# One decoder layer on eight cores: the last norm, residual and output with tokens on the partitions, and the down projection's sums in two PSUM banks

### What is the reference?

```python
def rmsnorm(x, w):
    y = x * lax.rsqrt(jnp.mean(x * x, axis=-1, keepdims=True) + EPS)
    return y * w

def decoder_layer(x, st, ...):               # D_MODEL 2048, D_FF 5632, float32
    u = rmsnorm(x, norm_pre_mix)
    mo, new_st = mixer(u, st, w_in, ..., w_out)
    x = x + rmsnorm(mo, norm_post_mix)
    u = rmsnorm(x, norm_pre_ffn)
    g, up = split(u @ w_gate_up)             # (2048, 2 x 5632)
    f = (silu(g) * up) @ w_down              # (5632, 2048)
    x = x + rmsnorm(f, norm_post_ffn)        # the change is here
    return x, new_st
```

### What was edited?

The tail works on rows. Bank 4 takes output columns 0 to 1023 (the first 512 on partitions 0 to 35, the next on 64 to 99) and bank 5 columns 1024 to 2047. After FFN units 5 and 9, sixteen matmuls each against the identity bring the residual `x1` and the norm's weights to rows in the same two banks, and ScalarE and VectorE copy them to `x1_rows` and `w_rows`, after which VectorE clears the partitions between the two sides. Behind the last unit ScalarE squares each bank with a running sum, two matmuls against `sel` add up and pair the sides, and Ln and Exp of one column give the scale. VectorE multiplies each bank by the weights, then by the scale with the residual added. Four stores, two from SyncE and two from ScalarE, write `y` as rows. The constant `sel` is widened to 100 columns, and the host no longer turns the output. Blank lines and plain uses of `sel` are left out.

```diff
...
     cols["group"] = np.stack([group == g for g in range(2)], 1) * 1.0
-    cols["sel"] = ((j[:, None] % LO) == np.arange(HQ)[None, :]) * 1.0
+    pair = np.arange(LO + HQ) % LO
+    cols["sel"] = (((j[:, None] % LO) == pair[None, :]) & (pair[None, :] < HQ)) * 1.0
     at, out, n = {}, [], 0
...
         f_ = lambda name, shape, dt=F32: sb(name, shape, dt, f_ctx)
-        y_rows = f_("y_rows", [OWN, D])
+        rows_c = ExitStack()
+        y_rows = sb("y_rows", [OWN, D], F32, rows_c)
+        rows_c.close()
+        x1_rows, w_rows = f_("x1_rows", [LO + OWN, 2, 512]), f_("w_rows", [LO + OWN, 2, 512])
         u2 = f_("u2", [P, KT, OWN])
...
         zr, sums, sums2 = f_("zr", [P, OWN]), f_("sums", [P, 2, OWN]), f_("sums2", [P, LO + OWN])
+        y_sum, y_sq = f_("y_sum", [LO + OWN, 2]), f_("y_sq", [LO + OWN, 512])
         fe, fa, fh = f_("fe", [P, 4, OWN]), f_("fa", [P, 4, OWN]), f_("fh", [P, H_ST, 4, OWN])
...
         f_pe = Steps(sem("f_pe"), "sel")
-        e_bank = Steps(sem("e_bank"), "b0 b1 b2 b3")
-        e_act = Steps(sem("e_act"), "rows0 rows2 sq0 sq1 ln r")
-        e_dve = Steps(sem("e_dve"), "rows1 rows3 suma zwa sumb zwb zra ya zrb yb")
-        e_pe = Steps(sem("e_pe"), "sel0 sel1 sel2 sel3 ss")
+        r_pe = Steps(sem("r_pe"), "x w")
+        r_pool = Steps(sem("r_pool"), "x gap")
+        r_act = Steps(sem("r_act"), "x w")
+        r_dve = Steps(sem("r_dve"), "x w gap")
+        e_bank = Steps(sem("e_bank"), "b0 b1")
+        e_act = Steps(sem("e_act"), "sq0 sq1 ln r")
+        e_dve = Steps(sem("e_dve"), "fw0 fw1 y0 y1")
+        e_pe = Steps(sem("e_pe"), "ss")
...
         spread = lambda t, n: t.unsqueeze(1).to_broadcast([P, n, OWN])
+
+        ROWS_OF = {6: ("x", x1_rows), 10: ("w", w_rows)}
...
-            for n, name in enumerate("ab"):
-                need(sp, (e_dve, 0, "y" + name))
-                sp.dma_start(O["y_t"][:, 8 * n:8 * n + 8, :], zw[:, 8 * n:8 * n + 8, :]).then_inc(y_stored, 16)
+            for n in range(2):
+                need(sp, (e_dve, 0, f"y{n}"))
+                sp.dma_start(O["y"][:, 1024 * n:1024 * n + 512], x1_rows[side(0), n, :]).then_inc(y_stored, 16)
             sp.wait_ge(stored, 16 * 2)
-            sp.wait_ge(y_stored, 16 * 2)
+            sp.wait_ge(y_stored, 16 * 4)
...
             pool.dma_start(O["conv"], conv_out[:, :, :, :]).then_inc(stored, 16)
+            pool.wait_ge(ffn_pads, 1)
+            need(pool, (o_pe, 0, "sel3"))
+            pool.memset(x1_rows[QUAD:LO, :, :], 0.0).then_inc(*r_pool.step("x"))
+            need(pool, (r_pool, 0, "x"))
+            pool.memset(w_rows[QUAD:LO, :, :], 0.0).then_inc(*r_pool.step("gap"))
...
                     o("r2", r_ffn[rows, :], r_ffn[rows, :], ACT.Exp, scale=-0.5)
+                if i in ROWS_OF:
+                    name, dst = ROWS_OF[i]
+                    runner(r_act, 0)(name, dst[side(0), :, :], psum[side(0), 4:6, :], ACT.Copy, (r_pe, 0, name), (r_pool, 0, "gap"), dep=False)
                 if kind == "gu" and j == 7:
...
             e = runner(e_act, 0)
-            squares_of_rows(e, 4, 0, e_pe)
-            e("ln", zr[:, :], psum[:, 2, 0:OWN], ACT.Ln, (e_pe, 0, "ss"), scale=1.0 / KT, bias=eps)
-            e("r", zr[:, :], zr[:, :], ACT.Exp, scale=-0.5)
+            rows = slice(0, LO + OWN)
+            for n in range(2):
+                e(f"sq{n}", y_sq[:, :], psum[rows, 4 + n, :], ACT.Square, (e_bank, 0, f"b{n}"), accum_out=y_sum[:, n:n + 1])
+            e("ln", r_ffn[rows, :], psum[rows, 0, 0:1], ACT.Ln, (e_pe, 0, "ss"), scale=1.0 / D, bias=eps_c[rows, 0:1])
+            e("r", r_ffn[rows, :], r_ffn[rows, :], ACT.Exp, scale=-0.5)
+            for n in range(2):
+                need(act, (e_dve, 0, f"y{n}"))
+                act.dma_start(O["y"][:, 1024 * n + 512:1024 * n + 1024], x1_rows[side(1), n, :]).then_inc(y_stored, 16)
...
                     if j == 0:
-                        need(pe, (f_dve, g, "h"))
+                        need(pe, (f_dve, g, "h"), (r_act, 0, "w"), (r_dve, 0, "gap"))
                     for n in range(4):
...
                             pe.wait_ge(*arrival(u, n))
-                        ins = own_tokens(n, 4 + n, fh[:, g % H_ST, j, :], u, 512 * n, g == 0 and j == 0, u == UNITS - 1)
-                        if u == UNITS - 1:
-                            ins.then_inc(*e_bank.step(f"b{n}"))
+                        ins = own_tokens(n, 4 + n // 2, fh[:, g % H_ST, j, :], u, 512 * n, g == 0 and j == 0, u == UNITS - 1)
+                        if u == UNITS - 1 and n % 2:
+                            ins.then_inc(*e_bank.step(f"b{n // 2}"))
                 if u < UNITS - 1:
...
                     mm(psum[0:LO + OWN, 6, 0:1], sums2[:, :], mean[:, 0:1]).then_inc(*o_pe.step("ss2"))
+                if i + 1 in ROWS_OF:
+                    name = ROWS_OF[i + 1][0]
+                    need(pe, (o_dve, 0, "xb"), (r_act, 0, "x") if name == "w" else (r_pe, -1, "x"), (r_dve, 0, "x") if name == "w" else (r_pe, -1, "x"))
+                    for k in range(KT):
+                        a = x1[:, k, :] if name == "x" else norms[:, 3 * KT + k:3 * KT + k + 1].to_broadcast([P, OWN])
+                        ins = mm(psum[side(k // 4), 4 + k // 8, (k % 4) * P:(k % 4) * P + P], a, ident)
+                    ins.then_inc(*r_pe.step(name))
                 if i in HIDDEN_AFTER:
                     hidden(HIDDEN_AFTER[i])
-            for n in range(4):
-                to_channels(n, 0, e_pe, e_act, e_dve)
-            mean_square(2, e_pe, e_dve)
+            need(pe, (e_act, 0, "sq1"))
+            for n in range(2):
+                ins = mm(psum[0:LO + OWN, 0, 0:1], C("sel")[0:LO + OWN, 0:LO + OWN], y_sum[:, n:n + 1], n == 0, n == 1)
+            ins.then_inc(*e_pe.step("ss"))
...
                 u = U_FF + i
+                if i in ROWS_OF:
+                    name, dst = ROWS_OF[i]
+                    s = runner(r_dve, 0)
+                    need(dve, (r_pe, 0, name), (r_pool, 0, "gap"))
+                    s(name, copy, dst[side(1), :, :], psum[side(1), 4:6, :], dep=False)
+                    if name == "w":
+                        need(dve, (r_act, 0, "w"))
+                        s("gap", dve.memset, psum[QUAD:LO, 4:6, :], 0.0, dep=True)
                 if kind == "gu" and j == 7:
...
             e = runner(e_dve, 0)
-            for n in (1, 3):
-                need(dve, (e_bank, 0, f"b{n}"))
-                e(f"rows{n}", copy, y_rows[:, 512 * n:512 * n + 512], psum[side(n), 4 + n, :], dep=False)
-            squares_and_weights(e, e_act, 0, 3)
+            rows = slice(0, LO + OWN)
+            for n in range(2):
+                need(dve, (e_act, 0, f"sq{n}"), (r_act, 0, "w"))
+                e(f"fw{n}", tt, w_rows[:, n, :], psum[rows, 4 + n, :], w_rows[:, n, :], ALU.mult, dep=False)
             need(dve, (e_act, 0, "r"))
-            for n, name in enumerate("ab"):
-                e("zr" + name, tt, half(zw, n), half(zw, n), half_tile(zr), ALU.mult, dep=False)
-                e("y" + name, tt, half(zw, n), half(zw, n), half(x1, n), ALU.add)
-
-
-OUTPUTS = {"y_t": (P, KT, OWN), "states": (P, H, CNS), "p_states": (P, H, CNS), "conv": (P, 3, H, 2 * HALO), "m": (H, 2)}
+            for n in range(2):
+                e(f"y{n}", stt, x1_rows[:, n, :], w_rows[:, n, :], r_ffn[rows, :], x1_rows[:, n, :], ALU.mult, ALU.add, dep=n == 0)
+
+
+OUTPUTS = {"y": (OWN, D), "states": (P, H, CNS), "p_states": (P, H, CNS), "conv": (P, 3, H, 2 * HALO), "m": (H, 2)}
...
```

More of the change, by code:

```diff
@@ L800, in squares_of_rows @@
                 for n in (0, 2):
-                    need(act, (e_bank if rows_at else o_bank, 0, f"b{n}"))
+                    need(act, (o_bank, 0, f"b{n}"))
                     s(f"rows{n}", y_rows[:, 512 * n:512 * n + 512], psum[side(n), rows_at + n, :], ACT.Copy, dep=False)
@@ L1222, in _ @@
             dve.wait_ge(const_in, 16)
-            a("selr", tt, sel_r[:, :], C("sel", LO + HQ), r_all[0:LO + HQ, TU - HQ:TU], ALU.mult, dep=False)
+            a("selr", tt, sel_r[:, :], C("sel", LO + HQ)[:, 0:HQ], r_all[0:LO + HQ, TU - HQ:TU], ALU.mult, dep=False)
             def take(h, i):
@@ L1568, in put_together @@
 def put_together(results):
-    y = [r["y_t"].transpose(1, 0, 2).reshape(D, OWN).T for r in results]
+    y = [r["y"] for r in results]
     C = lambda s: s[:, :, 0:P].transpose(1, 0, 2)
```

### What does the profiler show before the change?

The page is one execution under the profiler, slowest core; times in us unless marked ns, Lnnn a source line. Parts: engine busy times, 40 slices in busy tenths (PEclk is TensorE's granted clock), DMA queues, the critical chain, the costliest instruction groups (busy, mean ns, idle before and its releaser), DMA issues.

```text
span 850.0 us, 11392 instructions; the slowest of 8 cores (843.9 to 850.0 us)
## 1 busy us (share of the span) xinstructions
PE 720.0 (85%) x4472; PEld 435.3 (51%) x4472; DVE 283.6 (33%) x723; ACT 222.9 (26%) x570; POOL 40.2 (5%) x113
## 2 busy tenths in 40 slices
PE   5998999999999999999988899975666676575676
PEld 4786987879788787969444433311111111111112
DVE  6873574645557464655141300000000000000002
ACT  6543443635344363443221110000000000000001
POOL 1030010101001010100000000000000000000000
PEclk9998999999999999999999799999999999999998
DMA  9999855563645546365699999999999999999994
GB/s 274 347 301 344 248 172 204 152 259 109 204 160 171 201 153 258 106 228 191 214 327 341 328 333 344 346 347 330 339 347 345 327 337 350 343 337 337 344 348 166
DMA packets 34522, 231.85 MB, mean 273 GB/s; under 512 B 4653, under 2 KB 5045, under 8 KB 7333
## 3 DMA queue, kind: packets, MB, share of 16 engines
q1 hardware_dynamic: 33013, 227.43, 77.7%
q0 software_dynamic: 1312, 3.65, 2.9%
q10 hardware_dynamic: 144, 0.04, 0.0%
HBM read 228.62 MB, written 2.49 MB: 272 GB/s over the span
## 4 chain that ended last, share of the span: by engine, by line
PE 49%; DMA 41%; ACT 5%; DVE 3%; issue 2%; SPq 0%; ACTq 0%; DVEq 0%
PE psum L841 30%; DMA raw<-in_w_gate_up 24%; DMA raw<-in_w_down 8%; PE psum L845 7%; PE psum L847 6%; PE psum L846 6%; DMA raw<-in_w_in 4%; DMA raw_states<-in_w_down 4%; ACT sg L619 2%; ACT whi L441 1%; DMA x_t<-in_x_t 1%; DVE dec L1187 0%; DVE kn L1187 0%; PE psum L965 0%; PE psum L1069 0%
## 5 line engine op out<-in xcount | busy, mean ns | idle before, releaser
L841 PE MATMUL psum<-raw,u 128*36 128x512 f32 x656 | 155.1, 606 | 63.1 <-DMA raw<-in_w_gate_up 59.0
L845 PE MATMUL psum<-u_hl,whi 128*128 128x276 f32 x512 | 162.1, 317 | 1.4 <-DVE wlo L447 1.4
L847 PE MATMUL psum<-u_hl,wlo 128*128 128x276 f32 x512 | 149.1, 291 | 0.0
L846 PE MATMUL psum<-u_hl,whi 128*128 128x276 f32 x512 | 148.9, 291 | 0.0
L841 PEld LDWEIGHTS psum<-raw,u 128*36 128x36 f32 x656 | 35.3, 114 | 179.7 <-DMA raw<-in_w_gate_up 107.9
L845 PEld LDWEIGHTS psum<-u_hl,whi 128*128 128x128 f32 x512 | 97.8, 191 | 11.0 <-issue 8.4
L846 PEld LDWEIGHTS psum<-u_hl,whi 128*128 128x128 f32 x512 | 97.8, 191 | 0.0
L847 PEld LDWEIGHTS psum<-u_hl,wlo 128*128 128x128 f32 x512 | 97.4, 190 | 0.0
L841 PE MATMUL psum<-raw,fh 128*36 128x512 f32 x304 | 73.2, 608 | 24.2 <-DMA raw<-in_w_down 24.2
L1187 DVE TENSOR_SCALAR gu_rows<-psum,r_ffn 36x512 f32<-36x512 f32 x11 | 8.3, 756 | 241.5 <-PE psum L841 241.5
L447 DVE TENSOR_TENSOR wlo<-raw,whi 128x1024 fp32r<-128x1024 f32 x64 | 80.2, 1259 | 7.6 <-ACT whi L441 7.5
(11 more groups left out here) (252 smaller groups left out, 752.3 us busy)
## 6 DMA issues: line engine op xcount, KB each, us to landing
raw<-in_w_gate_up SPq DMA_DIRECT2D x82, 1024.0 KB, 32.9
raw<-in_w_in SPq DMA_DIRECT2D x64, 1024.0 KB, 7.2
raw<-in_w_down SPq DMA_DIRECT2D x37, 1024.0 KB, 32.8
raw<-in_w_out SPq DMA_DIRECT2D x16, 1024.0 KB, 6.6
raw_states<-in_w_down SPq DMA_DIRECT2D x6, 1024.0 KB, 32.7
raw_states<-in_w_gate_up SPq DMA_DIRECT2D x6, 1024.0 KB, 33.6
x_t<-in_x_t SPq DMA_DIRECT2D x4, 552.0 KB, 8.5
bcast<-gate_rows POOLq DMA_DIRECT2D x7, 202.5 KB, 6.3
```

What stands on the lines that cost most here:

```text
L841: return pe.matmul(out, a, b, start=start, stop=stop, skip_group_check=True)
L845: pe.matmul(out, w_high, u_hl[:, k, 0, :], start=start, stop=False)
L846: pe.matmul(out, w_high, u_hl[:, k, 1, :], start=False, stop=False)
L847: return pe.matmul(out, w_low, u_hl[:, k, 0, :], start=False, stop=stop)
```

### What were the times without the change?

| | before |
|---|---|
| time, median of 3 runs | 851.51 us (850.98 to 851.73) |
| span of the profiled execution, slowest core (5) | 850.0 us |
| spans of the eight cores | 843.9 to 850.0 us |
| TensorE busy | 720.0 us (85%) |
| VectorE busy | 283.6 us (33%) |
| ScalarE busy | 222.9 us (26%) |
| DMA, mean over the span | 273 GB/s |

### What was predicted before the run?

The prediction took the weight stream to bound the kernel up to the last matmul, then a dependent chain cut from 7.75 to 3.3 us, all else 0: 851.5 - 4.4 = 847.1 us, 8 times in 10 between 846.1 and 848.6.

### What happened to the run time?

New time over old: 0.9953, so close to no change.

| | before | after |
|---|---|---|
| time, median of 5 runs | 851.17 us (850.98 to 851.73) | 847.71 us, the undisturbed ones 846.1 to 848.66 |
| ratio after / before | | 0.9953, 95% interval 0.9939 to 0.9967 |
| span of the profiled execution, slowest core | 850.0 us (core 5) | 845.3 us (core 6) |
| last weight matmul to last VectorE operation, eight cores | 7.71 to 8.93, mean 7.99 us | 3.27 to 3.29, mean 3.28 us |
| from there to the span's end, eight cores | 2.23 to 2.34, mean 2.29 us | 2.69 to 3.02, mean 2.91 us |

The profiled execution of the kernel after took 847.71 us. One of its five runs, in which the cores of one die ran at a lower clock, is left out of the ratio. The ratio is worth 4.0 us (1 - 0.9953, times 851.17), with 2.8 to 5.2 us in the interval, and puts the kernel after at 847.2 us: faster by 0.5%, and clear of the noise.

A forecast was written before the change was run, and what follows sets the result against it.

The forecast's parts named there:

- Up to the last matmul the weight stream bounds the kernel, and behind it a dependent chain follows.: End of the down projection: its last two units wait for weights until 839.91 us, then a dependent tail of 7.75 us.
- The new chain takes 3.3 us: Tail after the change: square 0.69, two matmuls 0.45, Ln and Exp 0.52, two VectorE operations 1.50, gaps 0.15 us.
- 68 partitions for the square: Tail's square of 68x512: expected to take 0.59 us like the 36x512 copy, plus 0.10 for reading the accumulator.
- The old chain takes 7.75 us: Tail before the change: from the last matmul's end at 839.91 to the last VectorE operation's end at 847.66 us.
- The stores take about 2.3 us, as their size is the same: Behind the last VectorE operation: stores keep their size and take about 2.3 us, against 2.34 before.
- What is added during the FFN costs nothing: FFN stage: 32 matmuls for residual and weight rows, with copies, given 0 since queued loads cover a few microseconds of TensorE.
- Sums in shared banks do not run one after the other: Down projection: two column halves writing one bank ran before at 8 matmuls in 1.92 us, no slower than separate banks.
- The forecast's strongest way to slower: Down projection: serial shared-bank sums make units 3.6 us, not 1.9, adding 8 us: 855.5 us; chance of slower 0.03.
- 4.4 forecast: Whole tail: 3.3 us of chain against 7.75, so 4.4 us less.

### Why was the prediction right, and which of its terms were off?

The change moves the last norm, the residual and the output of one decoder layer from channels on the partitions to tokens on the partitions, with the rows of residual and norm weights made ready during the FFN and the down projection's sums in two PSUM banks. Forecast were 847.1 us, between 846.1 and 848.6; measured were 847.71 in the median of all five runs and 847.2 by the ratio, 0.9953 (0.9939 to 0.9967), against 851.17 before.

**The main cause** is that the turn to channels is gone from behind the last weights. Before, the row copies and 32 dependent small matmuls stood 3.7 us between the last weight matmul and the second square; after, 0.05 us. With the turn alone put back into the new tail the kernel took 855.3 us where the kernel before, run beside it, took 855.81, ratio 0.9997 (0.9984 to 1.0010): no gain was left. Its computing behind the last weights was 4.3 us longer in the mean of the cores (7.55 against 3.28), of 4.7 us that the change takes away there; the other 0.4 us is offset by stores that take 0.6 us longer. With the whole old tail put back and all else kept the ratio was 1.0000 (0.9991 to 1.0009): nothing but the tail gives anything that can be measured.

Point by point:

- *Up to the last matmul the weight stream bounds the kernel, and behind it a dependent chain follows.* Held. In both kernels the last sixteen records wait for the load of their weights and take 3.63 us.
- *The new chain takes 3.3 us: a square with its accumulator, two matmuls, Ln, Exp and two VectorE operations.* Measured 3.27 to 3.29 us on all eight cores. The terms on the slowest were 0.68 (forecast 0.69), 0.51 (0.45), 0.46 (0.52) and 1.42 (1.50), with gaps of 0.22 (0.15). The forecast wrote 68 partitions for the square, the kernel has 100; the time is that of 36 (0.60 us against 0.59), so nothing hung on it.
- *The old chain takes 7.75 us.* True of the profiled core, but the eight cores took 7.71 to 8.93, mean 7.99. This term was read off one core and was 0.24 us short. What differs among them is the clock: on core 3 of before it went from 1.00 to 0.50 while the 32 matmuls ran, and they took 4.75 us instead of 3.76. After the change the chain is the same on all cores to 0.02 us, with but 0.51 us of TensorE in it. A small part of the gain is that next to nothing is left in the tail for a lower clock to lengthen: 0.28 us by an estimate, the mean of before less its shortest, 7.99 - 7.71.
- *The stores take about 2.3 us, as their size is the same.* This is the step that failed: 2.91 us in the mean of the cores, 0.6 more than before. The bytes are the same, but they leave in four stores of 36 rows instead of two of 128. Windows from the last VectorE operation to the span's end, of the slowest core before and then after (from:to, length, busy time of the compute engines, granted clock, and last the DMA engines' busy share and GB/s):

```profile
847.66:849.16 1.50, 0.00 (x0) 0.00 (x0) 0.00 (x0) 0.00 (x0) 0.00 (x0) 0.50 0.57 194
849.16:850.00 0.84, 0.00 (x0) 0.00 (x0) 0.00 (x0) 0.00 (x0) 0.00 (x0) 0.50 0.00 0
```

```profile
842.43:843.93 1.50, 0.00 (x0) 0.00 (x0) 0.00 (x0) 0.00 (x0) 0.00 (x0) 0.50 0.58 165
843.93:844.43 0.50, 0.00 (x0) 0.00 (x0) 0.00 (x0) 0.00 (x0) 0.00 (x0) 0.50 0.27 94
844.43:845.30 0.87, 0.00 (x0) 0.00 (x0) 0.00 (x0) 0.00 (x0) 0.00 (x0) 0.50 0.00 0
```

  Before, the last packets start within 1.5 us and 0.84 us without any follow; after, they start within 2.0 us and 0.87 us follow. So the added time is 0.5 us in which the DMA engines still move output, and not a longer wait once all is moved. The packet counts of core 5 in the last microseconds, before and then after, show the form:

```profile
DMA packets 288, 0.30 MB, mean 27 GB/s; under 512 B 32, under 2 KB 288, under 8 KB 288
```

```profile
DMA packets 192, 0.30 MB, mean 23 GB/s; under 512 B 48, under 2 KB 48, under 8 KB 192
```

  The packets under 512 B are marks of completion: 32 for two stores, 16 each, against 48 for four, 12 each. By the Trainium skill ("DMA: Bandwidth & Descriptors", "Why a DMA increments its semaphore by 16 and not by 1") a copy is spread over the largest number of engines up to 16 that divides its slowest dimension; for 36 rows that is 12, and the trace agrees with 12 marks a store, also with the rows cut into pieces of 512 B. With the two ScalarE stores left out, half the output unwritten, the time behind the last operation was 2.22 us; with all four on SyncE it was 2.95. So the two extra stores cost it, and one queue for all is no cure. Whether it is their number, their bytes, the twelve engines in place of sixteen, or two stores starting at once stays open. The Trainium skill ("DMA: Bandwidth & Descriptors", "Issuing engines are not separate DMA queues") says that DMAs of several issuing engines run on the same 16 engines and that issuing from more of them saves only the issue itself. The trace agrees as far as it goes: with two queues the last issue ended 0.4 us behind the last VectorE operation, with one 0.9 to 1.1, and the whole took 2.91 us against 2.95, so that not even the saved issue time came through.
- *What is added during the FFN costs nothing.* Held. With the 32 preparation matmuls done four times over the kernel took 851.1 us, ratio 0.9942 (0.9922 to 0.9962), no worse than with them once, while TensorE's stretch without a gap went on to 580 us instead of 560 and the DMA share stayed at 0.99 to 1.01.
- *Sums in shared banks do not run one after the other.* Held: the last sixteen records of the down projection, two units, took 3.63 us in both kernels. The forecast's strongest way to slower, a down unit of 3.6 us and a time of 855.5 us, had no part in the outcome.

The two misses point in opposite ways, 0.24 us of gain unseen and 0.6 us of cost unseen, which leaves 4.1 us by the traces against 4.4 forecast and 4.0 measured. That they partly cancel is luck, and the forecast time is nearer the measured one for it than its terms were. The profiled spans differ by 4.7 us, more than that, because on the slowest core after the change the weight matmuls also ended 0.77 us sooner (839.14 against 839.91). With all but the tail in place the ratio was 1.0000, to 0.8 us, so this is most likely the scatter of single executions and not the change.

### What carries over to other kernels?

Behind the last load every dependent step counts in full: work out the result in the layout in which the last matmul leaves it, bring the other operands into that layout beforehand, in a stage that waits for loads, and pass only one column through TensorE. Where a core's tail has small matmuls in it, read the tail on all cores and not on the profiled one alone, as the clock may fall in it on some. Look at the number and the shape of the final stores as well as at their bytes: four of 36 rows in place of two of 128 gave back 0.6 us of 4.7.

### What did the runs show of the hardware beyond this?

- The TensorE clock fell from 2.4 to 1.2 GHz on some cores while TensorE was busy without a break, but with matmuls of 36 rows and 36 columns. In the kernel before, core 3's windows of 2 us show PE busy for 1.94 of 1.94 and 2.00 of 2.00 us with a granted clock of 1.00 and then 0.63. Core 5 ran the same matmuls at 1.00 throughout. When it falls differed from core to core in one execution, and what sets the moment no run here shows. Over the kernels with the turn, the turn took 3.76 to 4.96 us.
- A square with an accumulator on 100 partitions by 512 took 0.60 us, and the read of the accumulator began 0.11 us before the square's recorded end and added 0.08 us to it.
